# Modulation tiles of the first feed-forward: one by one between weight tiles, or four in a row

### What does this kernel compute?

```python
def adaln(cond, w, b):                  # w: 2048 x 12288 for each layer
    m = jax.nn.silu(cond) @ w + b
    return [t[:, None, :] for t in jnp.split(m, 6, axis=-1)]

def ffn(h, w1, w2):                     # w1: 2048 x 8192, w2: 8192 x 2048
    a = jnp.maximum(h @ w1, 0)
    return (a * a) @ w2
...
    hp = rmsnorm(yp, g_pre_ffn[layer]) * (1 + scf_p) + shf_p
    yp = yp + gf_p * rmsnorm(ffn(hp, w_ff1[layer], w_ff2[layer]), g_post_ffn[layer])
```

### What was edited?

The two tuples name the same M tile four times instead of four M tiles once each; which A tiles stand in which half, and the D blocks, stay.

```diff
-FF1_ADA, FF1_DIRECT = (7, 10, 13, 16, 24, 27, 30, 33, 41, 44, 47, 50), (20, 37, 54)
+FF1_ADA, FF1_DIRECT = (13,) * 4 + (30,) * 4 + (47,) * 4, (20, 37, 54)
 LAST_DIRECT = (20, 37)
 
-FF2_ADA = (0, 2, 4, 6, 9, 13, 17, 21, 26, 30, 34, 38, 43, 44, 45, 46, 47, 49, 51, 53)
+FF2_ADA = (3,) * 4 + (15,) * 4 + (32,) * 4 + (45,) * 4 + (51,) * 4
 FF2_DIRECT = (7, 24, 41, 58)
```

### Where does the old version spend its time?

How to read it: one execution, slowest core, us unless ns; L and a number is a source line. 1 busy time by engine, 2 the same in 40 slices (tenths; PEclk the granted TensorE clock), 3 DMA queues, 4 the chain that set the end, 5 groups by cost and what they waited for, 6 DMA issues and landing times.

```text
span 2380.1 us, 30444 instructions
## 1 busy us (share of the span) xinstructions
PE 2304.9 (97%) x11927; PEld 1801.0 (76%) x11927; DVE 1614.5 (68%) x2295; ACT 1055.3 (44%) x1428; POOL 84.8 (4%) x142
## 2 busy tenths in 40 slices
PE   7999989999999999999999999899999999999998
PEld 3766666678888887777776777776888888888886
DVE  3465754577777787777677768867778655556555
ACT  2433243434344344444344367754444444445443
POOL 2000000000000000000000011000000000000000
PEclk9999999999999999999999999999999999999999
DMA  9899897877777768777876967556777655655653
GB/s 342 322 329 346 291 320 269 317 267 269 257 270 243 262 226 297 255 268 273 299 260 224 327 225 245 194 187 220 262 236 223 204 186 177 197 195 183 204 195 106
DMA packets 306622, 593.20 MB, mean 249 GB/s; under 512 B 21520, under 2 KB 21776, under 8 KB 306224
## 3 DMA queue, kind: packets, MB, share of 16 engines
q1 hardware_dynamic: 300528, 576.91, 70.7%
q0 software_dynamic: 5952, 14.36, 2.0%
HBM read 587.76 MB, written 3.42 MB: 248 GB/s over the span
## 4 chain that ended last, share of the span: by engine, by line
PE 85%; DMA 6%; DVE 4%; ACT 3%; issue 1%; SPq 1%; DVEq 0%; POOL 0%; ACTq 0%; POOLq 0%
PE bank L768 22%; PE bank L758 15%; PE bank L760 14%; PE bank L759 14%; PE bank L770 11%; PE bank L704 4%; DMA raw<-in_w_ada 3%; DVE w_lo L1401 2%; DMA raw<-in_w_att_in 1%; PE bank L785 1%; ACT w_hi L1090 1%; SPq L543 1%; DMA raw<-in_w_att_out 1%; DMA raw<-in_w_rec_in 1%; PE bank L913 1%
## 5 line engine op out<-in xcount | busy, mean ns | idle before, releaser
L1401 DVE TENSOR_TENSOR w_lo<-raw,w_hi 128x1024 fp32r<-128x1024 f32 x712 | 865.0, 1221 | 356.9 <-ACT w_hi L1090 352.8
L1090 ACT ACTIVATE w_hi<-raw 128x1024 fp32r<-128x1024 f32 x712 | 744.0, 1055 | 760.6 <-PE bank L770 327.6
L768 PE MATMUL bank<-xt,w_hi 128*128 128x512 f32 x2560 | 914.7, 401 | 7.7 <-DVE R L1435 3.9
L770 PE MATMUL bank<-xt,w_lo 128*128 128x256 f32 x2560 | 717.7, 280 | 0.0
L758 PE MATMUL bank<-w_hi,xt 128*128 128x512 f32 x1568 | 623.2, 397 | 15.0 <-DVE w_lo L1401 8.2
L759 PE MATMUL bank<-w_lo,xt 128*128 128x512 f32 x1568 | 613.5, 391 | 0.0
L760 PE MATMUL bank<-w_hi,xt 128*128 128x512 f32 x1568 | 612.9, 391 | 0.0
L768 PEld LDWEIGHTS bank<-xt,w_hi 128*128 128x128 f32 x2560 | 480.8, 188 | 157.4 <-issue 23.4
L770 PEld LDWEIGHTS bank<-xt,w_lo 128*128 128x128 f32 x2560 | 483.3, 189 | 0.4
L758 PEld LDWEIGHTS bank<-w_hi,xt 128*128 128x128 f32 x1568 | 295.7, 189 | 132.7 <-issue 37.1
L760 PEld LDWEIGHTS bank<-w_hi,xt 128*128 128x128 f32 x1568 | 296.1, 189 | 63.5
(11 more groups left out here) (204 smaller groups left out, 972.5 us busy)
## 6 DMA issues: line engine op xcount, KB each, us to landing
raw<-in_w_ff SPq DMA_DIRECT2D x512, 512.0 KB, 4.8
raw<-in_w_ada SPq DMA_DIRECT2D x312, 512.0 KB, 6.3
raw<-in_w_att_in SPq DMA_DIRECT2D x72, 512.0 KB, 5.4
raw<-in_w_rec_in SPq DMA_DIRECT2D x64, 512.0 KB, 6.0
R<-in_w_ada SPq DMA_DIRECT2D x96, 256.0 KB, 6.0
raw<-in_w_att_out SPq DMA_DIRECT2D x32, 512.0 KB, 6.0
raw<-in_w_rec_out SPq DMA_DIRECT2D x32, 512.0 KB, 4.1
gate<-in_w_ada SPq DMA_DIRECT2D x48, 256.0 KB, 5.8
```

Of the source, the lines that this page charges most:

```text
L768: nc.tensor.matmul(ps[m][:, :], w_hi[:, h, k, m * P:(m + 1) * P], xt[:, c, :], start=(begin and k == 0), stop=False)
L770: mm = nc.tensor.matmul(ps[m][:, 0:NG * T], w_lo[:, h, k, m * P:(m + 1) * P], xt[:, c, 0:NG * T], start=False, stop=(end and k == 1))
L1090: nc.scalar.activation(w_hi[:, n % NSPLIT, :, :], raw[:, T4.p % NRAW, 2 * q:2 * q + 2, :], ACT.Copy)\
L1401: V.tensor_tensor(w_lo[:, n % NSPLIT, :, :], raw[:, T4.p % NRAW, 2 * q:2 * q + 2, :], w_hi[:, n % NSPLIT, :, :].bitcast(fp32), ALU.subtrac ...
```

### How long did it take before?

| | |
|---|---|
| median of 3 runs | 2379.61 us (2376.42 to 2380.23) |
| profiled execution | 2381.91 us, its span 2380.1 us |
| TensorE busy | 2304.9 us, 97% |
| VectorE busy | 1614.5 us, 68% |
| ScalarE busy | 1055.3 us, 44% |
| mean over the span | 249 GB/s, 593.20 MB moved |
| modulation matmuls (L704) | 1248 in 176.5 us |

### Faster or slower?

Slower: a run takes 1.8% more time than it did.

The changed kernel takes 2423.99 us (median of five runs, 2419.96 to 2429.22); the kernel before takes 2379.61 us (2376.07 to 2387.58) beside it. The ratio is 1.018 with a 95% interval of 1.0168 to 1.0192: it is slower by 44 us, inside the range of the prediction and 15 us above its likeliest value.

A forecast was written before the change was run, and what follows sets the result against it. TensorE was taken to set the pace, with transfers and splits hidden. Eight runs, each a 4.2 us pause or 3.2 net of the saving, give 26 us, plus 4 for hidden-activation splits: 30 us, so 2409 us, between 2395 and 2426.

The forecast's parts named there:

- the ring sets the pause: Behind each run of four, the next weight tile's transfer waits until TensorE has used the run's first tile; 7.8 us exposed.
- the other side: The weight tile behind a run is ready in time, leaving only 1.0 us saved per run: near 2372 us; faster 0.04.
- The size of the pause: Behind each of eight runs TensorE pauses 4.2 us; three before tiles splitting hidden activations add 4 us in all.
- The saving of a row: Four modulation tiles in a row take about 3.6 us on TensorE, some 1.0 less than four lone ones at 1.2.
- The sum of 30 us: Net loss over the eight runs: 26 us, plus 4 us for three before tiles that also split hidden activations.

### Why was the prediction right, and where its sum was short?

**The main cause.** All tiles of 1 MB go through one ring of four slots, and four modulation tiles in a row fill it. The weight tile behind them can be transferred only when TensorE has used the first of the four, so a transfer of 3.65 to 3.97 us and both splits (ScalarE's high part, then VectorE's low part) stand open before the next weight matmul. This happens eight times, and TensorE idles for 34.8 us, against 0.7 in the kernel before. Behind each pause it then works at half its clock for some microseconds, which is worth up to 20.7 us more. The runs themselves save about 9 us. That is 46 us against 44.2 measured in the two halves of the feed-forward. TensorE's busy time there bears the split out: 761.5 us against 751.6 before, 9.9 more although the runs save 9, which leaves about 19 us for the slow clock.

**That the ring sets the pause: right, and shown.** The prediction said that the slot of the run's first tile is what the next weight tile waits for. With the list of transfers unchanged, and the first tile of each run alone used one weight tile earlier, the kernel took 2393.0 us instead of 2423.99. With three tiles in a row, whose follower takes the slot of a weight tile, it took 2393.03. Either way 31 us of 44 come back, pause and slow clock together. What stays has another cause, told under the other side below.

**The size of the pause: right.** It was forecast as 37.6 us, from 4.2 a run and 4 for the tiles that also split hidden activations; it measured 34.8. Issue and landing were estimated at 0.4 and 4.1 us; the landing took 3.65 to 3.97 and started within 0.02 us of the last use of the slot, with no step for the issue in the chain. The three runs before tiles that also split hidden activations paused for 4.86 to 4.97 us where the others had 3.53 to 3.73; one more, at 5.41, waited besides its transfer for VectorE's product of a small piece (a 256 KB transfer for another modulation block, which VectorE multiplies and sums).

**The saving of a row: right.** Four in a row took 3.64 us, as forecast (3.6), against 4 times 1.2 alone: 1.2 us a run, where 1.0 was forecast.

**The term that was left out: the clock.** The sum of 30 us took every weight tile behind a pause at its usual price. In the changed kernel the granted clock was 0.50 (1.2 GHz) after TensorE had stood idle, and single matmuls took 0.63 us instead of 0.40. In ten microseconds behind each pause its mean was 0.69 to 0.83. With TensorE given zeros to add in the pause, the clock stayed at 1.00 behind seven of eight runs, and the kernel came down to 2415.84 us although the filling and the waits that remained took 4 us more than the pauses had. This term, up to 20.7 us, is more than the 15 us between the forecast 2409 and the measured 2424; the pauses, 2.8 us shorter than forecast, and the runs, which saved a little more, gave some of it back. That the measured time still lies in the range, 2 us under its upper end of 2426, is luck as far as the clock goes: no term of the sum stood for it. The Trainium skill's page "TensorE: Matmul & The Clock Gate", in its section "HAM oscillation — how this bites in real kernels", describes a kernel whose every tile starts at the low clock because TensorE waits for DMA before it. The trace agrees, with 0.50 behind the 5.41 us pause and 1.00 before it.

**What the prediction's other side got wrong.** It held that with the weight tile in time only the saving would be left, near 2372 us. The two kernels that free its slot in time, with three tiles in a row or with the first tile used earlier, took 2393, some 10 us more than the kernel before beside them. These 10 us hang on the small pieces: with fourteen of the sixteen pieces of each such block left out, three in a row took 2376.6 us and lone tiles without them 2380.08. In the chain with three in a row, pieces are issued behind the refill of the ring and land 9.8 to 11.4 us later; VectorE waits for them in order and makes the next low part late. But pieces took up to 10.0 us in the kernel before too, without holding TensorE up. Why the wait reaches TensorE with rows and not with lone tiles is argued from the order of issue and not shown.

### What carries over to other kernels?

In a ring, count the slots that a row of tiles holds until it is used: a row as long as the ring leaves nothing loaded for what comes behind it, and each time the full latency from transfer to operand is paid. A pause of TensorE is to be priced with the matmuls behind it as well, here up to 20.7 us more on 34.8 us of pauses. And a row that seems to fit may still cost time through small transfers that another engine waits for in order: three tiles in a row lost 10 us with them and gained 3.5 without.

### What was not expected of the hardware?

Narrow matmuls (28 columns, adding zeros) in the pause held TensorE's granted clock at 1.00 behind seven of eight pauses, and work of no use made the kernel 8 us faster than idling. Behind a rest of a pause of only 1.98 us the mean clock over ten microseconds was still 0.83.
